# Hybrid mixer kernel: paired state-space products, float32r row spreads, convolutions that read PSUM, and gate rows computed in two pieces

### What is the reference?

```python
def causal_conv(x, w, b):            # 4 taps per channel, padded with 3 zeros on the left
    y = lax.conv_general_dilated(x, w[:, None, :], (1,), [(3, 0)], feature_group_count=x.shape[-1], ...)
    return y + b

xbc = silu(causal_conv(xbc, conv_w, conv_b))       # state space: x, B, C (6 tiles of 128 channels)
dt = softplus(dt_raw + dt_bias); a = -exp(a_log)
a_cum = cumsum(dt * a)
scores = (C B^T) * exp(where(causal, a_cum_l - a_cum_s, -inf))
y = scores @ (x * dt) + x * d_skip                 # per head, 64 channels

qk = silu(causal_conv(qk, conv_w, conv_b))         # mLSTM: q, k (4 tiles)
b = cumsum(log_sigmoid(f_pre + fg_bias))
m = b + running_max(ig - b)
sc = (q k^T) * exp(b_l - b_s + ig_s - m_l)
h = (sc @ v) / maximum(abs(sum(sc)), exp(-m))
```

### What does the change do?

- `ssd_b` runs once for two heads. The products of the even head (columns 0 to 63 of the array) and of the odd head (64 to 127) alternate tile by tile, after both weighted triangles are there, in place of one head after its own triangle.
- The gate rows are split by VectorE into a float32r high and low part on two blocks of 32 partitions (`split_rows`); a spread is one float32r matmul over 64 partitions with a 0/1 column that adds both parts. There are twelve spreads in a layer.
- The convolutions read the projection from the PSUM bank; the last tap is computed over all 512 tokens and the other three are added to shifted ranges. `raw` and ScalarE's copy into it are gone, and the bank is claimed from VectorE.
- VectorE's gate chain is in two pieces, the second one (`gates_d`) after the convolution of x1; ScalarE's exponential of `rows2` (`gates_c`) moves behind the silu of B1.
- `zeros` has 256 columns instead of 512, so the zero store into `y` has packets of half the size.

The diff, without the lines that only pass `pick` on:

```diff
@@ -115,10 +115,10 @@
 def schedule():
 
     s = [("norm", None)]
-    s += [("proj", "small"), ("gates_a", None), ("proj", "x0"), ("gates_b", None), ("proj", "x1"), ("gates_c", None)]
+    s += [("proj", "small"), ("gates_a", None), ("proj", "x0"), ("gates_b", None), ("proj", "x1"), ("gates_d", None)]
     s += [("silu", "x0"), ("proj", "B0"), ("silu", "x1"),
-          ("proj", "B1"), ("silu", "B0"), ("proj", "C0"), ("silu", "B1"), ("gate_cols", None), ("proj", "C1"),
-          ("silu", "C0"), ("xdt", None), ("proj", "mq0"), ("silu", "C1"), ("proj", "mq1"), ("silu", "mq0"), ("proj", "mk0"),
+          ("proj", "B1"), ("silu", "B0"), ("proj", "C0"), ("silu", "B1"), ("gates_c", None), ("gate_cols", None), ("proj", "C1"),
+          ("silu", "C0"), ("xdt", None), ("split_rows", None), ("proj", "mq0"), ("silu", "C1"), ("proj", "mq1"), ("silu", "mq0"), ("proj", "mk0"),
           ("silu", "mq1"), ("proj", "mk1"), ("silu", "mk0")]
     fill = [("proj", "aq0"), ("proj", "aq1"), ("proj", "ak0"), ("proj", "ak1"), ("projT", "av0"), ("projT", "av1"),
             ("proj", "cq0"), ("proj", "cq1"), ("proj", "ckv"), ("proj", "z0"), ("proj", "z1"),
@@ -126,7 +126,7 @@
     for h in range(H):
         s += [("ssd_a", h)]
         s += [("projT", "mv0"), ("silu", "mk1"), ("projT", "mv1")] if h == 0 else [fill.pop(0)]
-        s += [("ssd_b", h)]
+        s += [("ssd_b", h // 2)] if h % 2 else []
     for h in range(H):
         s += [("ml_a", h), fill.pop(0)] + ([fill.pop(0)] if h == 2 else [])
         s += [("ml_b", h)]
@@ -268,6 +269,8 @@
                 dve.wait_ge(constants_in, 16)
                 dve.tensor_copy(ident_bf[:, :], C["ident"]).then_inc(vector.done, vector.step())
                 dve.tensor_copy(neg_bf[:, :], C["neg_row"]).then_inc(vector.done, vector.step())
+                for n, at in enumerate((Q_DT, Q_FG)):
+                    dve.tensor_tensor(pick[:, n * H:(n + 1) * H], C["ident"][:, at:at + H], C["ident"][:, at + 32:at + 32 + H], ALU.add).then_inc(vector.done, vector.step())
                 dve.tensor_copy(order_bf[:, 0, :], C["before"]).then_inc(vector.done, vector.step())
                 dve.tensor_copy(order_bf[:, 1, :], C["ones"]).then_inc(vector.done, vector.step())
                 dve.tensor_copy(token_bf[:, :, :], ccols[:, 2:2 + 2 * NT].rearrange("p (i c) -> p i c", i=NT)).then_inc(vector.done, vector.step())
@@ -326,6 +328,9 @@
         rstd, absden, tmp, au = (rs[:, i, :] for i in range(4))
         cols = sb("cols", [P, NT, P])
         neg_a = sb("neg_a", [P, NT, H])
+
+
+        rows_r = sb("rows_r", [P, 2, T], F32R)
         a_col = sb("a_col", [P, 1])
         xdt = sb("xdt", [P, NT, GW])
         v_aug = sb("v_aug", [P, NT, H, P])
@@ -337,7 +342,7 @@
         ckv = sb("ckv", [P, T])
         mx = sb("mx", [P, 2, 4 * NT])
         zero = sb("zero", [P, 1])
-        zeros = sb("zeros", [P, 512])
+        zeros = sb("zeros", [P, 256])
         cq = mixed[:, 6:8, :]
         zs = mixed[:, 2:4, :]
         os_ = mixed[:, 4:6, :]
@@ -380,9 +385,9 @@
                         sp.dma_start(w_ukv[:, :], A["w_ukv"][bass.ds(layer, 1), :, :].rearrange("o p n -> (o p) n")).then_inc(up_in, 16)
                     if n == 8:
 
-                        spare = A["y"][NE * CAP:(NE + SPARE) * CAP, :].rearrange("(p n) d -> p (n d)", p=P).rearrange("p (m d) -> p m d", d=512)
+                        spare = A["y"][NE * CAP:(NE + SPARE) * CAP, :].rearrange("(p n) d -> p (n d)", p=P).rearrange("p (m d) -> p m d", d=256)
                         sp.wait_ge(gpsimd.done, gpsimd.at("zeros"))
-                        sp.dma_start(spare, zeros[:, :].rearrange("p (o d) -> p o d", o=1).to_broadcast([P, 2 * SPARE, 512])).then_inc(spare_zeroed, 16)
+                        sp.dma_start(spare, zeros[:, :].rearrange("p (o d) -> p o d", o=1).to_broadcast([P, 4 * SPARE, 256])).then_inc(spare_zeroed, 16)
                     if n >= 2:
                         sp.wait_ge(gpsimd.done, gpsimd.at(f"lo{last_unit(n - 2)}/1"))
                     if n < NSL:
@@ -430,7 +435,10 @@
                 def proj(name):
 
                     b, n = pj(), UNITS.index(name)
-                    claim(b, scalar, name)
+                    if name in CONV_TILES:
+                        claim(b, vector, f"conv_{name}")
+                    else:
+                        claim(b, scalar, name)
                     for k in range(KD):
                         if k % (KD // 2) == 0:
                             pe.wait_ge(gpsimd.done, gpsimd.at(f"lo{n}/{2 * k // KD}"))
@@ -488,40 +496,47 @@
                                queries[at:at + n, i * P:T], True, True)
                     return m
 
-                def spread(b, row, rows, engine, reader):
+                def spread(b, h, rows, at, engine, reader):
 
                     claim(b, engine, reader)
-                    return mm(bank[b][:, :], C["ident"][:, row:row + 1].to_broadcast([P, P]), rows[:, :], True, True)
+                    one = (H if at else 0) + h
+                    return mm(bank[b][:, :], pick[at:at + 64, one:one + 1].to_broadcast([64, P]), rows_r[at:at + 64, rows, :], True, True)
 
                 def ssd_a(h):
                     if h % 2 == 0:
                         pe.wait_ge(scalar.done, scalar.at(f"silu_B{h // 2}"))
                         pe.wait_ge(scalar.done, scalar.at(f"silu_C{h // 2}"))
                         pair_scores(cv[f"B{h // 2}"], cv[f"C{h // 2}"], 0, P, f"ssd_w{h + 1}").then_inc(tensor.done, tensor.step(f"ssd_s{h}"))
-                    pe.wait_ge(vector.done, vector.at("rows1"))
-                    spread(5, Q_DT + h, rows1, scalar, f"ssd_e{h}").then_inc(tensor.done, tensor.step(f"ssd_r{h}"))
+                    pe.wait_ge(vector.done, vector.at("split_dt"))
+                    spread(5, h, 0, Q_DT, scalar, f"ssd_e{h}").then_inc(tensor.done, tensor.step(f"ssd_r{h}"))
 
                 def triangle(out, weight, h):
                     for i in range(NT):
                         m = mm(out[:, i * P:T], weight(i), tri[:, h % 2, PACK[i]:PACK[i] + T - i * P], i == 0, i == NT - 1)
                     return m
 
-                def ssd_b(h):
-                    if h % 2 == 0:
-                        claim(6, vector, f"ssd_y{h // 2}")
-                    pe.wait_ge(vector.done, vector.at(f"ssd_w{h}"))
+                def ssd_b(j):
+
+                    claim(6, vector, f"ssd_y{j}")
                     pe.wait_ge(vector.done, vector.at("xdt1"))
-                    lo = HD * (h % 2)
-                    triangle(bank[6][lo:lo + HD, :], lambda i: xdt[:, i, HD * h:HD * (h + 1)], h).then_inc(tensor.done, tensor.step(f"ssd_y{h}"))
+                    for h in (2 * j, 2 * j + 1):
+                        pe.wait_ge(vector.done, vector.at(f"ssd_w{h}"))
+                    for i in range(NT):
+                        for h in (2 * j, 2 * j + 1):
+                            lo = HD * (h % 2)
+                            m = mm(bank[6][lo:lo + HD, i * P:T], xdt[:, i, HD * h:HD * (h + 1)], tri[:, h % 2, PACK[i]:PACK[i] + T - i * P], i == 0, i == NT - 1)
+                            if i == NT - 1:
+                                m.then_inc(tensor.done, tensor.step(f"ssd_y{h}"))
 
                 def ml_a(h):
                     pe.wait_ge(scalar.done, scalar.at(f"silu_mq{h // 2}"))
                     pe.wait_ge(scalar.done, scalar.at(f"silu_mk{h // 2}"))
                     lo = HD * (h % 2)
                     pair_scores(cv[f"mk{h // 2}"], cv[f"mq{h // 2}"], lo, HD, f"ml_w{h}").then_inc(tensor.done, tensor.step(f"ml_s{h}"))
-                    spread(5, Q_KR + h, rows1, scalar, f"ml_e{h}").then_inc(tensor.done, tensor.step(f"ml_r{h}"))
-                    pe.wait_ge(scalar.done, scalar.at("rows2"))
-                    spread(7, Q_FG + h, rows2, vector, f"ml_d{h}").then_inc(tensor.done, tensor.step(f"ml_f{h}"))
+                    pe.wait_ge(vector.done, vector.at("split_kr"))
+                    spread(5, h, 0, Q_FG, scalar, f"ml_e{h}").then_inc(tensor.done, tensor.step(f"ml_r{h}"))
+                    pe.wait_ge(vector.done, vector.at("split_fg"))
+                    spread(7, h, 1, Q_FG, vector, f"ml_d{h}").then_inc(tensor.done, tensor.step(f"ml_f{h}"))
 
                 def ml_b(h):
                     claim(6, vector, f"ml_y{h}")
@@ -693,12 +708,7 @@
                     act.wait_ge(tensor.done, tensor.at(name))
                     if name == "small":
                         act_to(u[:, :], b[:, :], ACT.Identity, name, bias=pcol("gate_b"))
-                    elif name in CONV_TILES:
-                        n = CONV_TILES.index(name)
-                        if n >= 2:
-                            act.wait_ge(vector.done, vector.at(f"conv_{CONV_TILES[n - 2]}"))
-                        act_to(raw[:, n % 2, 3:3 + T], b[:, :], name=name)
-                    else:
+                    elif name not in CONV_TILES:
                         j = int(name[-1]) if name[-1] in "01" else 0
```

(53 more changed lines are left out.)

### Where does the old version spend its time?

The page is one execution under the profiler, slowest core; times in us unless marked ns, Lnnn a source line. Parts: engine busy times, 40 slices in busy tenths (PEclk is TensorE's granted clock), DMA queues, the critical chain, the costliest instruction groups (busy, mean ns, idle before and its releaser), DMA issues. The chain is left out here.

```text
span 1187.9 us, 12359 instructions
## 1 busy us (share of the span) xinstructions
PE 1011.3 (85%) x4288; PEld 692.1 (58%) x4289; DVE 641.2 (54%) x941; ACT 518.8 (44%) x886; POOL 249.4 (21%) x188
## 2 busy tenths in 40 slices
PE   2999999997896599999089999999979849999960
PEld 2787676554463466666077866764536527776630
DVE  5784244454323677776449723455361255777736
ACT  6545333536113365564254443345441125556622
POOL 1553213205000211110344331231230010111011
PEclk9999999999898799999588999999989968999985
DMA  5426001200205899993461721211030088999825
GB/s 189 167 96 259 36 19 71 106 1 27 98 1 226 333 348 414 418 418 154 171 221 72 249 80 44 71 36 71 1 124 0 36 322 331 407 410 412 360 83 206
DMA packets 45666, 210.47 MB, mean 177 GB/s; under 512 B 4256, under 2 KB 8608, under 8 KB 29216
## 3 DMA queue, kind: packets, MB, share of 16 engines
q1 hardware_dynamic: 38688, 184.45, 40.2%
q0 software_dynamic: 6912, 25.17, 5.8%
HBM read 171.85 MB, written 37.75 MB: 176 GB/s over the span
## 5 line engine op out<-in xcount | busy, mean ns | idle before, releaser
L1071 POOL TENSOR_TENSOR w_lo<-ring,w_hi 128x512 fp32r<-128x512 f32 x104 | 139.1, 1347 | 264.4 <-ACT w_hi L661 262.9
L1474 DVE TENSOR_TENSOR gu_lo<-w_gu,gu_hi 128x2048 fp32r<-128x2048 f32 x64 | 146.5, 2291 | 87.7 <-ACT gu_hi L1346 87.7
L415 PE MATMUL bank<-hT_hi,w_hi 128*128 128x512 f32 x416 | 175.8, 423 | 9.2 <-ACT conv L661 5.5
L415 PE MATMUL bank<-hT_lo,w_hi 128*128 128x512 f32 x416 | 164.1, 395 | 0.0
L415 PE MATMUL bank<-hT_hi,w_lo 128*128 128x512 f32 x416 | 164.0, 394 | 0.0
L1346 ACT ACTIVATE gu_hi<-w_gu 128x2048 fp32r<-128x2048 f32 x64 | 122.3, 1913 | 75.2 <-PE bank L1243 75.2
L1243 PE MATMUL bank<-w_down,hidT 128*128 128x512 f32 x256 | 115.4, 593 | 1.5 <-ACT hidT L1371 1.5
L1243 PE MATMUL bank<-gu_hi,xT_hi 128*128 128x512 f32 x256 | 105.3, 411 | 6.4 <-DVE xT_lo L1479 6.4
L1234 POOL DMA_INDIRECT xe<-h,idx x32 | 41.9, 1308 | 296.0 <-DVE ye L1541 213.6
L1243 PE MATMUL bank<-gu_hi,xT_lo 128*128 128x512 f32 x256 | 101.9, 398 | 0.0
L1243 PE MATMUL bank<-gu_lo,xT_hi 128*128 128x512 f32 x256 | 101.8, 397 | 0.0
(11 more groups left out here) (242 smaller groups left out, 1665.3 us busy)
## 6 DMA issues: line engine op xcount, KB each, us to landing
w_gu<-in_w_moe SPq DMA_DIRECT2D x64, 1024.0 KB, 11.0
w_down<-in_w_moe SPq DMA_DIRECT2D x32, 1024.0 KB, 7.2
ring<-in_w_in SPq DMA_DIRECT2D x24, 1024.0 KB, 4.8
y<-ye SPq DMA_DIRECT2D x32, 512.0 KB, 5.9
y<-zeros SPq DMA_DIRECT2D x2, 5120.0 KB, 19.9
residual<-arena SPq DMA_DIRECT2D x2, 2048.0 KB, 13.5
ring<-in_w_out SPq DMA_DIRECT2D x4, 1024.0 KB, 4.8
arena<-residual SPq DMA_DIRECT2D x2, 2048.0 KB, 8.0
```

What stands on the lines that cost most here:

```text
L415: return pe.matmul(out, lhsT, rhs, start=start, stop=stop, skip_group_check=True)
L1071: pool.tensor_tensor(w_lo[:, n % 2, HALF[part], :], ring[:, slot % 2, HALF[part], at:at + P], w_hi[:, n % 2, HALF[part], :].bitcast(F32), ...
L1474: tt(w_lo[:, part, :], w_gu[:, e % GU_AHEAD, part, :], w_hi[:, part, :].bitcast(F32), ALU.subtract).then_inc(vector.done, vector.step(f"w_ ...
```

### How long did it take before?

| | |
|---|---|
| time, median of 3 | 1184.79 us (1184.33 to 1187.8) |
| the profiled execution | time 1190.14 us, span 1187.9 us, granted clock 0.932 |
| TensorE busy | 1011.3 us (85%), 4288 instructions |
| VectorE busy | 641.2 us (54%), 941 |
| ScalarE busy | 518.8 us (44%), 886 |
| GpSimd busy | 249.4 us (21%), 188 |

### Faster or slower?

Slower: a run takes 0.61% more time than it did.

| | before | after |
|---|---|---|
| time, median | 1184.56 us (1183.01 to 1187.8, 4 runs) | 1192.91 us (1191.93 to 1194.57, 4 runs) |
| ratio | | 1.0061, 95% interval 1.0039 to 1.0084 |
| profiled execution, time and span | 1190.14 and 1187.9 us | 1193.36 and 1191.3 us |
| TensorE busy | 1011.3 us | 987.5 us |

The changed kernel is slower by 8.3 us, although TensorE is busy for 23.8 us less. The profiled execution of the kernel before was 5.6 us above the median of its runs, at a granted clock of 0.932 where the runs of it beside the experiments had 0.935 to 0.943; the two profiles are therefore only 3.4 us apart, and their stages explain that much of the difference directly. Where the other 5 us of the measured 8.3 us lie is not shown.

What follows compares the result with a forecast made beforehand. TensorE was taken to bound the mixer stage. 1184.8 - 14 (spreads) + 3 (given back) - 3 (pairs) + 1 (held bank) + 1 (store packets, row split) = about 1173 us; centre 1171 us, range 1160 to 1181.

Steps and rivals of the forecast that it cites:

- 3 us given back: Chain from spread to weighted triangle keeps its length; TensorE already waits 0.7 us there in state-space heads; costs 3 us.
- banks held by late convolutions: Strongest way to a slower end: TensorE stalls some 9 us in each layer, ending near 1190 us; slower had 0.06.
- the price of the held bank: Projections: C0 waits 3 to 4 us a layer until VectorE reads B0, replacing a 2.7 us ScalarE wait; 1 us added.
- shorter spreads reach the end: TensorE bounds the mixer stage, so what leaves its queue there, 14.0 us from spreads in two layers, shortens the span.
- six short steps: Six short split instructions per layer on VectorE, counted with the zero store's smaller packets as 1 us lost.
- The spreads: Two float32 instructions become one float32r of about 0.217 us: 0.58 us saved 24 times in two layers, 14.0 us.
- The pairs: State-space products of neighbouring heads write disjoint column halves; full overlap saves 8 us over two layers, none nothing; counted 3.
- The convolutions: VectorE's conv steps take 0.744 us from a bank against 1.193 us from SBUF; ten ScalarE copies go; 1 us added.

### Why was the prediction wrong?

The forecast was 1171 us (1160 to 1181), from 14 us less for shorter row spreads with 3 us given back, 3 us for pairing the state-space products, 1 us lost where a PSUM bank is held until VectorE has convolved it, and 1 us for the smaller packets of a store and the split of the rows; the sum of 1173 us was then moved to 1171. Measured were 1192.9 us, slower than before by 8.3 us. The forecast had named this end itself, banks held by late convolutions with a stall of some 9 us a layer and about 1190 us, and gave a slower kernel a chance of 0.06. Two steps failed: the price of the held bank, and that shorter spreads reach the end.

**The main cause is the bank that VectorE holds.** With the results of the first eleven projections on four banks instead of two, and nothing else changed, the kernel took 1171.6 us: the hold on two banks costs 21.3 us, and with four the kernel is 1.2% faster than the kernel before instead of 0.6% slower. With the convolutions alone put back to ScalarE's copy, on two banks, it took 1177.5 us. The prediction had named this wait, but sized the term at 1 us: 3 to 4 us of wait a layer against the 2.7 us that TensorE waited for ScalarE before. In the profiled executions the projections are 10.5 us longer than before over the two layers, and the waits are 8.1 us in the first layer and 5.9 us in the second. The forecast's own figures already gave more than it said: gates until 53.05 us and two convolutions of 2.8 us put the end of tile B0's convolution at 58.7 us and the wait for a bank due near 54 at 4.7 us. Three more things were left out of the sum:

- The gates took longer on VectorE. I took their length, 10.2 us, from the kernel before. There ScalarE stood for 6.5 us in its queue, waiting for the last gate row, and made no weight halves in that time, so GpSimd was idle for 9.4 us and most of VectorE's small steps ran alone. The change moves that exponential out of ScalarE's way; the weight halves flow, GpSimd works in the middle of the gates, and the two pieces take 5.1 and 8.3 us in the first layer, 4.1 and 6.9 us in the second, where the GpSimd steps fall differently. A convolution from the bank takes 3.2 us and not 2.8. B0's convolution ended at 60.6 us and not near 58, and its bank was waited for 5.77 us (4.28 us in the second layer).
- The wait was priced as its own length. Behind the 5.77 us wait TensorE ran at the lower of its two clock levels for a while: a projection unit of 8.5 us instead of 5.7 us, and the same in the second layer. The Trainium skill ("TensorE: Matmul & The Clock Gate", "What's actually happening") describes the reduced clock as the state that activity releases; the trace agrees in kind, with a granted clock of 0.67 between 60 and 70 us behind that wait and 1.00 in the next 10 us.
- The split of the rows (six VectorE steps, from 79.7 to 85.2 us) sits in the same late queue ahead of a convolution that holds a bank, and adds a wait of 1.57 us in each layer. I had counted these as six short steps, within the 1 us for them and the store's smaller packets.

**The spreads.** Their busy time fell as priced, from 12.2 to 5.0 us a layer (the forecast was 12 x 0.58 = 7.0 us). The step that failed is that this reaches the end. With float32 spreads put back and the split of the rows gone the changed kernel was 9.5 us faster, and with four banks, where the split of the rows hides, the two forms stood within 2.2 us of each other (1169.5 with float32, 1171.6 with float32r), which their intervals do not tell apart. In the state-space heads, where TensorE waits 1.4 us for the triangle with either form, the four short spreads saved 0.7 us a layer and not the 4 x 0.58 = 2.3 us of the forecast; why so little is open. In the mLSTM heads TensorE is not what bounds: from the end of one head's product to the next one's start, where one projection unit stands between (twice a layer), it takes 10.5 us, before the change and after it, over ScalarE's absolute value, VectorE's maximum, reciprocal (3.35 us), scaling and diagonal, ScalarE's exponentials and VectorE's weighting. TensorE has about 10 us of scores, spreads and projection to do in that time with float32 spreads, and waits 0.8 us. Two spreads a head shorter by 1.17 us together (1.98 to 0.81 us) make this wait 2.04 us, and the product behind it took 3.6 instead of 2.4 us, at a granted clock of 0.66 between 195 and 199 us. I had seen a wait of 0.7 us for the weighted triangle and took 3 us as given back over two layers, when the mLSTM stage as a whole gave back all of its saving and grew by 1.3 us a layer. With the diagonal of the next head moved ahead of the reciprocal the kernel fell from 1171.6 to 1158.0 us and those 10.5 us to 9.2, which shows the chain to be the bound there: one changed order on VectorE was worth about as much as the rest of that kernel against the kernel before (13.0 us). Whether shorter spreads pay once the chain is shorter was not run.

**The pairs.** Here the step held and was counted low. Even and odd heads overlap fully, 16 instructions in the 2.37 us of 8. With one head at a time the changed kernel took 1198.0 us, 5.1 us more; 3 us were counted. The Trainium skill ("TensorE: Matmul & The Clock Gate", "Part 3: Packing small matmuls — row/col tiling") says that matmuls on different parts of the array run concurrently; the trace agrees, in float32 and on the two halves of the columns. The pair needs both triangles, so 1.4 us a layer are waited where 0.7 us were before.

**The convolutions.** The steps from PSUM measure 0.749 us, as the 0.744 us of a similar step said. Over four banks they give 1171.6 us, against 1177.5 us for the same kernel with ScalarE's copy on two banks; ScalarE's copy with four banks was not run, so the gain of the reading alone is not shown.

That the centre of the forecast, 1171 us, is what the four-bank kernel took is an accident of the same sum: the spreads gave next to nothing and the unblocked projections gave more than I had seen, 61.4 us against 66 to 67 before. Most of that goes with the new order of the gates, argued from this: with ScalarE's copy put back on two banks the projections still take 62.1 us. In the kernel before, ScalarE's 6.5 us at the last gate row made TensorE wait 2.7 us and run the next unit in 7.5 instead of 5.8 us. The forecast knew the 2.7 us, but set it against the held bank and left the slower unit out.

What stays open: of the 9.5 us by which float32 spreads were better on two banks, some 3 us lie in the first layer's projections, which took 73.2 us in the changed kernel and 70.4 us in the one that only had its heads unpaired. There, as in the second layer of the changed kernel (70.5 us), the gates take 11.0 us and not 13.4, and the long wait is 4.3 us and not 5.8; how often an execution has the worse order, one profile each does not tell. The two-piece gates, the moved exponential and the smaller packets of the store were not tested by themselves.

### What carries over to other kernels?

Reading a result straight from its PSUM bank moves the release of the bank from a copy engine with slack to the end of another engine's queue. Before doing it, lay that queue out over time, with everything else that stands in it, and count the banks that its lateness needs; here four instead of two were the whole cure. Work taken off the busiest engine pays only where that engine ends the wait: with waits of 0.5 to 0.8 us on the same tile in each iteration, look at the loop of the other engines first, since a saving on the engine that waits can lengthen the wait and cost clock too, as it did in the mLSTM heads here. And when a change removes a wait on one engine, ask what its neighbours do in the freed time to the step that is timed.

### What did the runs show of the hardware?

A VectorE step with two SBUF tensors has no fixed duration beside a busy GpSimd. The convolution steps on either side (minimum, median, maximum in ns, in the kernel before and the changed one):

```profile
L877 DVE SCALAR_TENSOR_TENSOR conv<-raw,par,conv x28: 750/1202/1778, 39.5 to 94.5; 128x512 f32<-128x512 f32 x28
```

```profile
L889 DVE SCALAR_TENSOR_TENSOR conv<-bank,par,conv x24: 747/749/751, 38.4 to 90.8; 128x511 f32<-128x511 f32 x8, 128x510 f32<-128x510 f32 x8, 128x509 f32<-128x509 f32 x8
```

With one operand in PSUM all 24 take 0.75 us; with both in SBUF only the fastest do. The three steps from PSUM cover 511, 510 and 509 of the 512 columns. A gate scan of 1.22 us that began at 52.95 us took 2.34 us beside a GpSimd step from 52.93 to 54.22 us. The Trainium skill ("SBUF — State Buffer", "SBUF: two separate sides") calls this a port pair that is locked for a whole instruction by whichever of the two starts first, when the VectorE step has two SBUF inputs or runs in a mode that uses both ports; the trace agrees, since the scan ends 1.07 us after GpSimd's step. A step with one SBUF input is held too: a gate step of 0.42 us that began at 56.05 us took 1.37 us beside a GpSimd step from 55.65 to 57.14 us. So the 0.44 us by which the mean convolution step got shorter are not a faster read, for the fastest from SBUF take 0.75 us as well; they are the waits for GpSimd.
